# Channel tiles in two halves of 256 outputs, with the high and low halves of the tokens in one matmul of 512 columns

**Profiler page.** One profiled execution on the slowest core, in us unless ns is written; L12 is line 12 of the kernel. 1 busy time (PEld: TensorE's weight loads), 2 busy tenths in 40 slices (PEclk: granted clock), 3 DMA queues, 4 the chain that ended last, 5 costly groups with the idle time before them and its releaser, 6 DMA issues.

```text
span 2936.2 us, 30854 instructions
## 1 busy us (share of the span) xinstructions
PE 2467.8 (84%) x12244; PEld 1757.5 (60%) x12244; DVE 1629.0 (55%) x2253; ACT 948.7 (32%) x1548; POOL 698.7 (24%) x751
## 2 busy tenths in 40 slices
PE   7999888999999899999899287777777777777776
PEld 6997777899889789888689132222222322222222
DVE  4757495544455554456457966656555445444444
ACT  4557454533676444444554010000010001000001
POOL 5003151000000000540000243333333333333331
PEclk9999999999999999999899699999999999999999
DMA  5643304555444446333354799999999999999997
GB/s 190 212 147 129 129 1 144 172 186 179 153 157 158 158 135 215 129 115 116 101 191 139 315 406 421 421 422 421 422 421 422 421 422 422 421 422 422 421 422 319
DMA packets 200415, 779.65 MB, mean 266 GB/s; under 512 B 16564, under 2 KB 20880, under 8 KB 134096
## 3 DMA queue, kind: packets, MB, share of 16 engines
q0 software_dynamic: 74400, 537.15, 44.2%
q1 hardware_dynamic: 125872, 240.53, 24.7%
HBM read 775.54 MB, written 2.10 MB: 265 GB/s over the span
## 4 chain that ended last, share of the span: by engine, by line
DMA 34%; PE 26%; DVE 5%; issue 1%; ACT 1%; POOL 0%; DVEq 0%; ACTq 0%; POOLq 0%
DMA VROW<-in_peer_v_dram,WORK 34%; PE bank L1741 25%; DMA UROW<-in_peer_u_dram,WORK 1%; DVE WL L1110 1%; DVE BIG L1701 1%; DVE WORK L1406 0%; DVE BIG L1407 0%; DVE WORK L1409 0%; DVE WORK L1408 0%; PE bank L1800 0%; DVE WORK L1405 0%; ACT WH L613 0%; DVE BIG L1416 0%; DVE WORK L1418 0%; DVE BIG L1414 0%
## 5 line engine op out<-in xcount | busy, mean ns | idle before, releaser
L1741 PE MATMUL bank<-VROW,WORK 128*128 128x512 f32 x2024 | 928.5, 604 | 366.6 <-DMA VROW<-in_peer_v_dram,WORK 299.7
L1741 PEld LDWEIGHTS bank<-VROW,WORK 128*128 128x128 f32 x2024 | 368.4, 191 | 926.1 <-issue 744.6
L1701 DVE CUSTOM_DVE_ANT_0 BIG<-UROW,bank 128x2048 f32<-128x2048 f32 x256 | 585.5, 2288 | 562.6 <-DMA UROW<-in_peer_u_dram,WORK 548.0
L1110 DVE TENSOR_TENSOR WL<-RAW,WH 128x1024 fp32r<-128x1024 f32 (+2 forms) x456 | 543.0, 1200 | 528.7 <-ACT WH L613 527.3
L1741 PE MATMUL bank<-HH,WH 128*128 128x256 f32 x2128 | 609.1, 286 | 8.4 <-issue 4.8
L613 ACT ACTIVATE WH<-RAW 128x1024 fp32r<-128x1024 f32 (+2 forms) x456 | 464.2, 1034 | 445.1 <-PE bank L1741 444.7
L1741 PE MATMUL bank<-HL,WH 128*128 128x256 f32 x2128 | 603.3, 284 | 0.0
L1741 PE MATMUL bank<-HH,WL 128*128 128x256 f32 x2128 | 603.2, 283 | 0.0
L1741 PEld LDWEIGHTS bank<-HH,WH 128*128 128x128 f32 x2128 | 407.7, 192 | 15.9 <-issue 14.0
L1741 PEld LDWEIGHTS bank<-HL,WH 128*128 128x128 f32 x2128 | 407.8, 192 | 0.1
L1741 PEld LDWEIGHTS bank<-HH,WL 128*128 128x128 f32 x2128 | 407.7, 192 | 0.0
(11 more groups left out here) (325 smaller groups left out, 1729.7 us busy)
## 6 DMA issues: line engine op xcount, KB each, us to landing
RAW<-in_w_in_odd_dram SPq DMA_DIRECT2D x64, 1024.0 KB, 5.1
RAW<-in_w_in_even_dram SPq DMA_DIRECT2D x48, 1024.0 KB, 5.0
RAW<-in_w_in_dram SPq DMA_DIRECT2D x44, 1024.0 KB, 4.9
RAW<-in_w_out_even_dram SPq DMA_DIRECT2D x16, 1024.0 KB, 5.0
RAW<-in_w_out_odd_dram SPq DMA_DIRECT2D x16, 1024.0 KB, 5.0
RAW<-in_w_out_dram SPq DMA_DIRECT2D x16, 1024.0 KB, 5.3
RAW<-in_peer_wq_dram SPq DMA_DIRECT2D x16, 1024.0 KB, 5.2
UROW<-in_peer_u_dram,WORK POOLq DMA_INDIRECT x256, 27.0
```

The costliest lines, as they stand in the source:

```text
L1110: dve.tensor_tensor(WL[:, sl:sl + 2, 0:w], raw[:, k0:k0 + 2, 0:w], WH[:, sl:sl + 2, 0:w].bitcast(F32), ALU.subtract).then_inc(s["wl_done"], 1)
L1701: dve.tensor_tensor_reduce(out=JUNK[:, n % 2, :], in0=UROW[:, b, :], in1=TT, op0=ALU.mult, op1=ALU.add, scale=1.0, scalar=0.0, accum_out=D ...
L1741: return pe.matmul(dst, lhsT, rhs, start=start, stop=stop, skip_group_check=True)
```

**Timings so far.**

| what | value |
|---|---|
| time, median of 3 runs | 2936.0 us (2935.48 to 2937.61) |
| profiled execution, its own time | 2937.92 us |
| its span in the profile, granted clock | 2936.2 us, 0.976 |
| busy share of the span: PE, PEld, DVE, ACT, POOL | 84%, 60%, 55%, 32%, 24% |
| channel matmuls, 256 columns (in 33 tiles) | 2112 of each of three kinds, mean 284 to 286 ns |
| token matmuls, 512 columns | 704 of each of three kinds, mean 394 to 401 ns |
| ACT writes WH, DVE writes WL, per step | 1.03 us, 1.20 us |
| ACT copies 384 columns out of PSUM (attention) | 0.47 us |
| load of 1 MB of weights, issue to landing | 4.9 to 5.3 us |
| DMA rate in the projections; in the last layer | 101 to 215 GB/s; about 421 GB/s |

**Reference program.**

```python
h = rmsnorm(x, ln)            # (256 tokens, 2048)
proj = h @ w_in               # even_in, odd_in, two_in: some 6,000 to 8,200 outputs each
aq, ak, av, ag, ... = split(proj)   # queries, keys, values, gates
x = x + y @ w_out             # after attention, recurrence, convolution
...
act = gelu(einsum('thkd,td->thk', u[ib], tb))      # last layer: 128 gathered rows of u and of v per token
out = einsum('thk,thkd->td', gb * act, v[ib])
```

**Modification.** Of the 33 channel tiles, those of kind chan, silu, scaled and eighth are halved, except the first tile of a phase and the last two of even_in; plain tiles stay. A halved tile works on outputs 0 to 255 over the whole contraction in its steps 0 to 3, and on outputs 256 to 511 in steps 4 to 7. Each half has a pair of banks of its own, and a bank now holds, for 128 outputs, the high tokens' sum in its first 256 columns and the low tokens' sum in its last 256. HH and HL lie in one buffer HX, and one matmul moves both, 512 columns; the product with WL still moves 256. ACT copies the low sums to the destination, DVE adds the high sums and then scales. All four RAW buffers are needed in the first half and come free in the second.

```diff
+def halved(r, i):
+
+    t = r["base"] + i
+    whole = t == first_tile(r["phase"]) or r["phase"] == "even_in" and t > last_tile("even_in") - 2
+    return r["kind"] in ("chan", "silu", "scaled", "eighth") and not whole
+
+
+HALVED = [halved(r, i) for r in RUNS for i in range(r["n"])]
+PAIR = [0]
+for _t in range(N_TILES):
+    PAIR.append(PAIR[_t] if HALVED[_t] else 1 - PAIR[_t])
...
-                        sp.wait_ge(s["wl_done"], 8 * (t - 1) + 2 * (j + 1))
+                        sp.wait_ge(s["wl_done"], 8 * (t - 1) + (4 + j + 1 if HALVED[t - 1] else 2 * (j + 1)))
...
+            def half_low(r, i, t, half):
+
+                act.wait_ge(s["ws_used"], 8 * t + 4 * (half + 1))
+                act.activation(half_dst(r, i, half), half_sums(t, half, 1), ACT.Copy).then_inc(s["low_out"], 1)
+
             def leave(r, i, parity, t):
 
                 kind = r["kind"]
+                if HALVED[t]:
+                    half_low(r, i, t, 1)
...
+                    if HALVED[t]:
+                        if sub < 4:
+                            act.wait_ge(s[f"w_full{sub}"], 16 * (t + 1))
+                        act.wait_ge(s["ws_used"], 8 * t + (sub - 3))
+                        act.activation(halves(WH, sub), raw_half(sub), ACT.Copy).then_inc(s["wh_done"], 1)
+                        continue
                     if sub % 2 == 0:
...
+                if HALVED[t]:
+                    half_low(r, i, t, 0)
...
+            def leave_half(r, i, t, half):
+
+                dve.wait_ge(s["r_set"], NORMED.index(r["phase"]) + 1)
+                dve.wait_ge(s["low_out"], 2 * sum(HALVED[:t]) + half + 1)
+                dst = half_dst(r, i, half)
+                link(dve.tensor_tensor(dst, half_sums(t, half, 0), dst, ALU.add))
+                rs = RS[:, :].unsqueeze(1).broadcast_to([P, 2, T])
+                if r["kind"] in ("chan", "silu"):
+                    ins = dve.tensor_tensor(dst, dst, rs, ALU.mult)
+                else:
+                    by = float(C_HD if r["kind"] == "scaled" else F_HD) ** -0.5
+                    ins = dve.scalar_tensor_tensor(dst, dst, by, rs, ALU.mult, ALU.mult)
+                ins.then_inc(s["half_left" if half == 0 else "t_scaled" if r["kind"] == "silu" else "tile_free"], 1)
+
             def leave(r, i, parity, t):
+                if HALVED[t]:
+                    leave_half(r, i, t, 1)
+                    return
                 if r["kind"] in ("chan", "silu", "scaled", "eighth"):
...
                     dve.wait_ge(s["wh_done"], 8 * t + sub + 1)
+                    if HALVED[t]:
+                        dve.tensor_tensor(halves(WL, sub), raw_half(sub), halves(WH, sub).bitcast(F32), ALU.subtract)\
+                            .then_inc(s["wl_done"], 1)
+                        continue
...
+                if HALVED[t]:
+                    leave_half(r, i, t, 0)
...
-                    if sub == 0 and (r["base"] >= 2 or i >= 2):
+                    if sub == 0 and t >= 1 and HALVED[t - 1]:
+
+                        pe.wait_ge(s["half_left"], sum(HALVED[:t]))
+                    elif sub == 0 and t >= 2:
 
                         pe.wait_ge(s["tile_free"], t - 1)
+                    if sub == 4 and HALVED[t]:
+
+                        pe.wait_ge(s["tile_free"], t)
                     if sub == 0 and r["phase"] == "peer_q" and isinstance(i, int) and i >= 2:
 
...
                     pe.wait_ge(s["wl_done"], 8 * t + sub + 1)
+                    if HALVED[t]:
+                        pair = 1 - parity if sub >= 4 else parity
+                        for kk in range(4):
+                            kt = 4 * (sub % 4) + kk
+                            for c in range(2):
+                                dst = bank[2 * pair + c]
+                                cs = slice(c * P, (c + 1) * P)
+                                mm(dst.rearrange("p (a t) -> p a t", a=2), halves(WH, sub)[:, kk, cs], HX[:, :, kt, :],
+                                   kt == 0, False)
+                                ins = mm(dst[:, 0:T], halves(WL, sub)[:, kk, cs], HH[:, kt, :], False, kt == KT - 1)
+                        ins.then_inc(s["ws_used"], 1)
+                        continue
                     for kk in range(2):
```

More of the change, by code:

```diff
@@ L154, in over_tiles @@
     for r in [r for r in RUNS if r["phase"] == phase]:
[L155 to L165, removed]
+        for i in range(r["n"]):
+            body(r, i, PAIR[r["base"] + i], i == 0)
 class Chain:
@@ L193, in layer_sb @@
                 return layers.enter_context(nc.sbuf_tensor(name, shape, dt))
-            HH = layer_sb("HH", [P, KT, T], F32R)
-            HL = layer_sb("HL", [P, KT, T], F32R)
+            HX = layer_sb("HX", [P, 2, KT, T], F32R)
+            HH, HL = HX[:, 0, :, :], HX[:, 1, :, :]
             WH = layer_sb("WH", [P, 8, NW], F32R)
@@ L245, in two_blocks @@
             const_in vec_in masks vec_t cols_set x_in lnf_in out_done eps_set act_chain dve_chain pool_chain
-            w_full0 w_full1 w_full2 w_full3 w_gate0 w_gate1 w_gate2 w_gate3 g_t wh_done wl_done ws_used tile_free
+            w_full0 w_full1 w_full2 w_full3 w_gate0 w_gate1 w_gate2 w_gate3 g_t wh_done wl_done ws_used tile_free half_left low_out
             n_rstd n_sq n_sum n_x n_t n_xt n_h n_l r_diag r_row r_set t_scaled y_ready y_h y_l
@@ L324, in two_blocks, with raw_half, half_dst, half_sums @@
         XT = BIG[:, 12:15, :].rearrange("p a (b t) -> p (a b) t", t=T)
+        def raw_half(sub):
+            raw = RAW[:, sub % 4, :].rearrange("p (k n) -> p k n", k=4)
+            return raw[:, :, (sub // 4) * 256:(sub // 4 + 1) * 256]
+        def half_dst(r, i, half):
+            return BIG[:, r["dest"] + i, half * 512:(half + 1) * 512].rearrange("p (c t) -> p c t", c=2)
+        def half_sums(t, half, low):
+            pair = 1 - PAIR[t] if half else PAIR[t]
+            return banks[:, 1024 * pair:1024 * (pair + 1)].rearrange("p (c a t) -> p c a t", c=2, a=2)[:, :, low, :]
+        def halves(tile, sub):
+            return tile[:, 2 * (sub % 4):2 * (sub % 4) + 2, :].rearrange("p a (b n) -> p (a b) n", n=256)
         block = ctx.enter_context(nc.Block())
@@ L599, in split @@
                         if not first:
-                            leave(r, i - 1, 1 - parity, t - 1)
+                            leave(r, i - 1, PAIR[t - 1], t - 1)
                         elif pending:
                             leave(*pending.pop())
+                    if HALVED[t]:
[4 more added lines that the diff above has]
+                        continue
                     if sub % 2 == 0:
@@ L800, in scores_out @@
                     act.wait_ge(s["q_s"], 2 * i + m + 1)
-                    act.activation(SC[:, m, i * NW:(i + 1) * NW], bank[2 * ((Q_TILE + i) % 2) + m], ACT.Copy,
+                    act.activation(SC[:, m, i * NW:(i + 1) * NW], bank[2 * PAIR[Q_TILE + i] + m], ACT.Copy,
                                    scale=SM[:, 20 + m:21 + m])\
@@ L1950, in scores @@
                 for m in range(MT):
-                    ps = bank[2 * ((Q_TILE + i) % 2) + m]
+                    ps = bank[2 * PAIR[Q_TILE + i] + m]
                     for j in range(4):
```

**After the run.** About level: a run takes 0.42% less time than it did.

| what | before | after |
|---|---|---|
| time, median | 2937.53 us (6 runs, 2935.48 to 2938.26) | 2924.98 us (6 runs; five lie between 2923.14 and 2925.59) |
| ratio of after to before | | 0.9958, 95% interval 0.9944 to 0.9971 |
| profiled execution, its span | 2936.2 us | 2923.7 us |

The change is worth 12.5 us, 0.42%. One run of after, at a mean granted clock of 0.617, took 4259.8 us and has no part in the ratio; the median of the other five is 2924.50 us.

The account below looks back on a forecast made before the run. TensorE was taken to set the time where the change acts. 25 halved tiles saving 0.85 us each gave 21 us, less 3 us for a few tiles beside attention, for a forecast of 2918 us, range 2911 to 2931.

Parts of the forecast that it names:

- TensorE sets the time, and a halved tile saves 0.85 us: Channel tiles: TensorE is busy throughout; 64 wide and 64 narrow matmuls replace 192 narrow, 22.2 us instead of 23.0.
- 25 tiles save 21 us, less 3 us for a few tiles beside attention: All halved tiles: 25 x 0.85 = 21 us saved, minus 3 us for a few with attention steps in between.
- Both other engines have room, and a tile is free some 8 us after its last matmul: Evictions: added scalar copies and vector operations fit; silu tiles free after some 8 us, banks needed after some 11 us.
- Weight loads arrive in time: First half tile: four pieces, 1 MB per 2.8 us, landing about 5 us after issue with some 9 us allowed.
- The spacing of 347 ns holds everywhere: Halved tiles: wide matmuls take 227 ns and narrow ones 120 ns start to start, with no slower spacing allowed for.
- The way to the other side: Each half: late banks or weights stop TensorE 1.5 us in 25 tiles, 37 us lost, kernel 2952 us; chance slower 0.06.

**Why the prediction was right or wrong.**

The kernel took 2924.98 us; the forecast was 2918 us, 2911 to 2931. The main cause of the gain is the one that the forecast named. A matmul of 512 columns starts the next one after 227 ns and two of 256 columns after 240 ns, so the product of high weights with high and low tokens costs 13 ns less as one matmul. With the halves kept and the wide matmul taken back, the kernel took 2939.56 us, slower than before (2936.16 us on that chip), and a quiet tile took 23.04 us, as before the change; with the wide matmul it took 22.19 us. The restructuring alone is a cost of 3.4 us; the wide matmul is what pays. Tiles are numbered from 0 below, in the order in which they run; 25 of the 57 are halved. A stand is a wait of TensorE between two matmuls.

- *TensorE sets the time, and a halved tile saves 0.85 us.* Right in the 13 tiles that have no side work (attention, recurrence, convolution) between their steps: 11.05 us together. Halving only these gave 2926.2 us, 10.0 us under before.
- *25 tiles save 21 us, less 3 us for a few tiles beside attention.* This is the step that was mis-sized. The other 12 tiles save 1.5 us in place of 10.2, so the deduction had to be 8.7 us and not 3. It was an allowance for a few tiles beside attention, without a sum of its own. Of the 7 us by which the time missed the forecast, 5.7 us are this, and 1.5 us are the time before, which was 2936.0 us when the forecast was made and 2937.53 us with three more runs. What took the 8.7 us follows.
- *Both other engines have room, and a tile is free some 8 us after its last matmul.* The room was read between 100 and 200 us, where nothing runs beside the tiles. There it held: a silu tile was free 5.2 us after its last matmul had started (125.79 to 130.97 us). It did not hold in two places. In odd_in's silu tiles beside attention, the new copy of the low sums waits for attention's exponentials on the scalar engine, and the vector engine's add and scale, silu, and the next split of weights all wait for it. TensorE's stands grew by 0.9 us (tile 30) and 0.5 us (tile 31, for the most part because TensorE comes sooner and this chain does not), and by 0.75 us at the end of the phase. With silu moved behind the next split, the two stands in the tiles vanished (30.27 to 28.80 us, and 27.36 to 26.37 us). In tile 47, beside the convolution, the vector engine was busy for 24.44 of 25.30 us before, so its new work made the tile longer (25.33 to 25.96 us), with a stand of 1.0 us at its end while the vector engine ran without a gap; moving silu did nothing there. For tile 47 the cause is read from the trace and not shown by a run of its own.
- *Weight loads arrive in time.* Right as far as TensorE goes. The scalar engine waited 2.4 and 2.3 us for loads beside tile 47, but those splits were ready 6.0 and 3.8 us before the vector engine came to them.
- *The spacing of 347 ns holds everywhere.* It does not: behind many groups of small matmuls the pairs run at about 353 ns, and in three variants of the changed kernel all 64 pairs of tile 41 did, with no side work in it. By the distances between matmuls this costs 3.9 us in eleven tiles (their projection matmuls, with stands left out, save 0.33 to 0.73 us a tile where 0.85 was due). The forecast had no term for it. It had a sign before the change: in a token tile next to attention, six starts of 512 columns took 1.40 us, 233 ns each, where 227 was read in a tile without it.
- The sum of the 8.7 us: 3.9 us of spacing in eleven tiles; 3.2 us of stands (0.9 and 0.5 us in tiles 30 and 31, 0.75 us at the end of odd_in, 1.0 us in tile 47); 1.2 us in stands and side work between tile 48 and the next projection; 0.4 us in tile 8. In the last two the clock was low for part of the time, and by other lengths in each execution, so they are not laid to one cause.

The rows of that token tile, in the timeline of the kernel before:

```profile
256.46 0.40 PE L1741 MATMUL bank<-WL,HH 128*128 128x512 f32 x1
...
257.86 0.39 PE L1741 MATMUL bank<-WL,HH 128*128 128x512 f32 x1
```

On the cost of one matmul, the Trainium skill (TensorE: Matmul & The Clock Gate, "Wait — 56ns, not 53.3ns?") states for back-to-back matmuls at the full clock a start-to-start distance of N/2.4 GHz plus about 2.5 ns, with 215.7 ns measured for 512 columns. By it, 1600 matmuls saved would be an estimated 4 us. In this kernel, where every matmul has a weight load of its own ahead of it, 512 columns take 227 ns and 256 take 120, which is 13 ns over N/2.4 GHz, and the gain of 0.85 us a tile goes with the 13; the measurement decides.

The way to the other side, new stands of 1.5 us in each of 25 tiles, did not come: the stand in tile 30 is 1.57 us, but 0.66 us of it was there before, and new or longer stands, by 0.5 to 1.0 us, are in four places (tiles 30, 31 and 47, and the end of odd_in).

**What to carry to other kernels.**

Two matmuls with the same stationary operand are worth joining up to 512 columns: here it took 13 ns off each pair, a cost that the mean duration of one hides and the distance between starts shows. What the joining needs elsewhere, here a copy out of PSUM on the scalar engine ahead of the vector engine's eviction, is to be costed in the busiest stretch of those engines and not in a quiet one: 8.7 of the 21 us expected went there and into the spacing of matmuls beside other work, for the most part. When a change is the same for all tiles, a table of durations tile by tile, before and after, finds at once where it did not pay.

**What the runs showed of the hardware that was not expected.**

- A wide and a narrow matmul in turn keep one of two spacings, 347 or about 353 ns a pair, with no wait in the trace. Behind a group of small matmuls or a stand it is the one or the other, and it then lasts until the next such interruption: all 64 pairs of tile 41 at 353 ns in three kernels (22.61 us), and at 347 ns in the changed one (22.19 us). After the stand of 1.57 us in tile 30 the spacing was the fast one, after that of 1.09 us in tile 31 the slow one. Three narrow matmuls stay at 360 ns beside the same work. With the narrow matmul first in each pair, tile 7 came down to 348 ns and tile 41 went up to 353. The mechanism stays open.
- The wide matmul saves only at the full clock. At 1.2 GHz, in tile 8, a pair took 0.64 us after (218.99 to 219.63 us), and three narrow matmuls took 0.64 us before (224.11 to 224.75 us); the 13 ns do not show there.
- TensorE's clock fell in idle stretches, and how long it stayed low differs between executions. The first tile of odd_out follows a stand of 10 us. Before, the granted clock is 0.50 (1.2 GHz) from 966.2 to 969.1 us and 1.00 (2.4 GHz) behind that; after, it is 0.50 from 954.7 to 960.5 us. Over the whole tile this is 0.93 before and 0.88 after, and the tile takes 23.3 and 24.6 us. The first tile of even_in has it the other way round, 0.88 and 24.7 us before, 0.93 and 23.5 us after. Tile 8 took 36.64 us before and 36.24 us after, but 37.83 us in the kernel that leaves it whole as before, at a granted clock of 0.91 in place of 0.95. Such differences of 1.2 to 1.3 us a tile are as large as the effects looked for here, and are why single tiles and not only the total were compared.

Windows before, then after (length, busy us, the clock third from the end):

```profile
966.20:989.50 23.30, 23.30 (x97) 19.17 (x98) 11.81 (x10) 7.83 (x8) 0.00 (x0) 0.93 0.59 201
24.50:49.20 24.70, 24.70 (x97) 20.15 (x98) 12.40 (x12) 14.42 (x16) 21.61 (x47) 0.88 0.56 190
```

```profile
954.70:979.30 24.60, 24.60 (x96) 20.14 (x97) 11.83 (x10) 7.85 (x8) 0.00 (x0) 0.88 0.59 189
24.30:47.80 23.50, 23.49 (x96) 19.24 (x97) 12.28 (x12) 14.28 (x16) 20.84 (x40) 0.93 0.59 198
```
